# Gate over sum of the first block's attention: in the turn of the probabilities, by a diagonal from ScalarE

## The chip, the cores and the metric

The kernel runs on one core of one Trainium2 chip. The metric is the device time of the whole execution in microseconds, as the median of repeated executions.

## The reference

The reference is two transformer blocks behind one another, for one sequence of 256 tokens of width 1024, all in float32. The first block has two layers. In each, eight heads attend in three branches: over 15 compressed keys, over selected blocks of keys (here all causal ones), and over a window. Each branch has its own softmax and its own gate per token and head:

```
def masked_softmax(s, mask):
    ...
    p = jnp.exp(s - m)
    return p / jnp.maximum(jnp.sum(p, axis=-1, keepdims=True), jnp.finfo(jnp.float32).tiny)
...
        p_c = masked_softmax(s_c, mask_c)
        o_c = jnp.einsum('bqkgn,bnkd->bqkgd', p_c.astype(v_cmp.dtype), v_cmp)
...
        return gc[..., 0:1] * o_c + gc[..., 1:2] * o_s + gc[..., 2:3] * o_w
```

Beside the attention each layer has a causal convolution over 31 taps with a layer norm. Behind it comes a dense feed-forward part in layer 0 and eight experts in layer 1. The second block has two layers with a sliding-window attention and a neighbourhood attention.

## The kernel before

The kernel is written engine by engine: each engine has its own list of instructions, and semaphores order them against one another. Weights come through a ring of slots by DMA.

The first block's attention works in 12 batches per layer (`first_batches`): two tiles of 128 tokens, two groups of four heads, three branches. In each tile and group the branches come in the order compressed (15 keys), selected, window; these two have 128 keys for the first tile of tokens and 256 for the second. Batches 0, 3, 6 and 9 are thus the compressed ones. A batch's four heads lie beside one another in `prob`, which holds four batches.

For batch i the work is this. TensorE computes the scores (`scores`, L1013). VectorE takes them with mask and negated scale and gets their extreme (`shift`, L2187). ScalarE computes the exponentials in place and their sums (`exp`, L1833). VectorE computes one over the sum times the gate, four numbers per token (`shares`, L2225 to L2232), and multiplies the probabilities of each head by its number (L2236). TensorE turns blocks of 128 by 128 probabilities by transposes into a bank `pt` (`turn`, L932), four blocks to a bank; a batch of 256 keys fills two. VectorE copies the even bank to `probT` (`take_even`, L2250), ScalarE the odd one (`take_odd`, L1823). TensorE multiplies values and turned probabilities into `po` (`output`, L1061), where the three branches add up, and VectorE takes the result (`result`, L2265).

The lists are staggered. TensorE's goes: output of i-1, turn of i, scores of i+3, one tile of weights of the second block's modulation (`ada_tiles`, L910, now and then L925). For batches 5 and 9 sums of the convolution follow (L1698). VectorE's goes: shift of i+2, even copy of i, result of i-1 after every third batch, shares of i+1, then pieces of the convolution (`conv_beside`). ScalarE's goes: odd copy of i with the exponentials of i+2. Ahead of batch 0's turn TensorE multiplies 30 taps of the convolution (L1551), for which ScalarE had made diagonals out of the identity (L1955). Turning by a diagonal also stands elsewhere: `turn_tokens` (L940) turns and scales x with one matmul per block.

The second block's attention uses the same functions with `gate` being None: there the sums are applied to the output instead, and the order of ScalarE's signal `probT_odd` (L1866) concerns it too.

Of the kernel before, what the change touches and what calls it, by code (L numbers as in the profile page):

```python
# [20 lines left out]
ALU = mybir.AluOpType  # L21
ACT = mybir.ActivationFunctionType
AX = mybir.AxisListType

P = 128
# [226 lines left out]
def build(nc, a, out):  # L252
    ctx = ExitStack()
    with ctx:
# [284 lines left out]
        choice = work[:, 1024:1056].rearrange("p (t c e) -> p t c e", t=QT, c=2)  # L539
        turned_in = prob[0:32, 0:2 * P]  # L540
        diagonals = biasb[:, 0:DIAGONALS * P].rearrange("p (s n) -> p s n", s=DIAGONALS)
        glog = small[:, 0:QT * 24].rearrange("p (t n) -> p t n", t=QT)
        head_roots = small[:, 64:88].rearrange("p (t h) -> p t h", t=QT)
        w2v = w2[:, :].rearrange("p (l w d) -> p l w d", l=2, w=2)
# [327 lines left out]

        @block.tensor
        def _(pe):
            waited = {}
            due = counter(waited)
            pos = {"tile": 0, "t": 0}
            moe_loads = [0] * SLOTS
# [52 lines left out]
            def transpose(dst, src, n=P):  # L931
                return pe.transpose(dst, src, ident[0:n, 0:n])  # L932
# [49 lines left out]
            def attention(batches, layer1=False, mods=0, beside=None, conv=None, behind_sums=False, meanwhile=None,  # L982
# [37 lines left out]
                def turn(i):  # L1020
                    b = batches[i]
                    if b.gate is not None:
                        pe.wait_ge(prob_ready, due("prob_ready"))
                    for t_ in range(b.nkc):
                        blocks = [divmod(n, b.nkc) for n in range(4 * t_, 4 * t_ + 4)]
                        if b.gate is None:
                            t, filled = turn_into(i * b.nkc + t_), even_filled
                        else:
                            t, filled, uses, emptied = bank()
                            pe.wait_ge(emptied, uses)  # L1030
                        for n, (j, kc) in enumerate(blocks):
                            if b.gate is None and kc == 0:
                                pe.wait_ge(exp_done, exps[i] + j + 1)
                            w = min(P, b.nk - kc * P)
                            o = b.prob_at(i, j) + kc * P
                            ins = transpose(t[0:w, n * P:n * P + P], prob[:, o:o + w])
                            if n == 0:
                                behind(ins)

                        ins.then_inc(odd_filled if t_ % 2 else filled, 1)  # L1040
# [716 lines left out]
        def _(act):  # L1757
# [51 lines left out]
            def exps(batches, mods_beside=0, conv=None):  # L1809
                last = len(batches) - 1  # L1810
                order = turn_order(passing_bank()) if batches[0].gate is None else None

                def take_odd(i, t_):
                    b = batches[i]
                    act.wait_ge(odd_filled, due("odd_filled"))
                    if b.gate is None:
                        bk = order[(i * b.nkc + t_) % 3]
                        src, emptied = turn_bank[bk], turn_free[bk]
                    else:
                        bk = passing_bank()  # L1820
                        src, emptied = pt[bk], bank_emptied[bk]
                    w = min(P, b.nk)
                    act.activation(probT[0:w, t_ * 512:t_ * 512 + 512], src[0:w, :], ACT.Copy)\  # L1823
                       .then_inc(odd_copied, 1)
                    act.wait_ge(odd_copied, due("odd_copied"))
                    act.sem_inc(emptied, 1)

                def exp(i, j):
                    b = batches[i]
                    if j == 0:  # L1830
                        act.wait_ge(shifted, due("shifted"))
                    o = b.prob_at(i, j)
                    act.activation(prob[:, o:o + b.nk], prob[:, o:o + b.nk], ACT.Exp, scale=-1.0,  # L1833
                                   bias=den[:, 8 + (i % 4) * 4 + j:9 + (i % 4) * 4 + j],
                                   accum_out=den[:, 24 + (i % 4) * 4 + j:25 + (i % 4) * 4 + j]).then_inc(exp_done, 1)
                    if b.sink and j == 3:
                        v = den[:, 40 + (i % 4) * 4:44 + (i % 4) * 4]
                        act.activation(v, v, ACT.Exp).then_inc(exp_done, 1)

                def copy_shares(i):  # L1840
                    act.wait_ge(output_done, due("output_done"))
                    if batches[i].gate is None:
                        act.activation(chunks[:, 0:S], po[:, S:2 * S], ACT.Copy).then_inc(shares_copied, 1)

                for j in range(4):
                    exp(0, j)
                for j in range(4):
                    exp(1, j)
                if conv is not None:
                    o = COL["conv_b"] + CC * conv + TENSOR_CHANNEL  # L1850
                    act.wait_ge(conv_multiplied, (conv + 1) * TAPS)
                    act.activation(y[:, TENSOR_CHANNEL, :], po[:, S:2 * S], ACT.Identity, bias=colA[:, o:o + 1])\
                       .then_inc(conv_taken, 1)
                lead = batches[0].ahead
                for i, b in enumerate(batches):
                    if i and batches[i - 1].gate is None:
                        copy_shares(i - 1)
                    todo = [j for j in range(4) if 1 < i + lead <= last]
                    for t_ in range(1, b.nkc, 2):
                        take_odd(i, t_)  # L1860
                        if todo:
                            exp(i + lead, todo.pop(0))
                    while todo:
                        exp(i + lead, todo.pop(0))
                    if b.nkc > 1:
                        act.sem_inc(probT_odd, 1)  # L1866
                    if i < mods_beside:
                        mod_rows(1)
                    if conv is not None and i == CONV_SUMS[0] + 2:

                        act.wait_ge(conv_stage, due("conv_stage"))
                        act.activation(y2, y, ACT.Square).then_inc(conv_squared, 1)
                if batches[last].gate is None:
                    copy_shares(last)
                else:
                    due("output_done", sum(b.gate == 2 for b in batches))
# [158 lines left out]
        def _(ve):  # L2035
# [11 lines left out]
            def go(ins):  # L2047
                chain[0] += 1
                ins.then_inc(vector_chain, 1)
# [117 lines left out]
            def attention(batches, beside=None, into=hTv, conv=None, around_shares=None, meanwhile=None):  # L2167
# [49 lines left out]
                def shares(i):  # L2217
# [9 lines left out]
                    if b.gate is None:  # L2227
# [3 lines left out]
                    g = free(glog[:, b.qt, 3 * h0 + b.gate:3 * h0 + b.gate + 1], [[3, 2], [12, 2]])  # L2231
                    link(ve.tensor_tensor(den_.rearrange("p (s t) -> p s t", s=2),  # L2232
                                          den_.rearrange("p (s t) -> p s t", s=2), g, ALU.mult))
                    for j in range(4):
                        o = b.prob_at(i, j)
                        go(ve.tensor_scalar(prob[:, o:o + b.nk], prob[:, o:o + b.nk], den_[:, j:j + 1], None, ALU.mult))  # L2236
                    tell(prob_ready)

                def take_even(i, t_):
                    b = batches[i]  # L2240
# [938 lines left out]
```

## Time and profile before

| | |
|---|---|
| median of 3 runs | 2737.92 us (2737.26 to 2740.18) |
| profiled execution | 2743.33 us |
| its span | 2741.4 us |
| granted TensorE clock, mean | 0.989 |

In the profile PE is TensorE's matmuls, PEld its weight loads, DVE is VectorE, ACT ScalarE, and a q behind a name is the engine's sequencer. A matmul in float32 shows as two instructions, a transpose as one. A number in brackets behind a timeline row is the idle time ahead of it and what ended it. An operand such as 128*15 128x128 is the stationary tile and the moving one. PEclk is the granted clock as a share of 2.4 GHz.

### The profile page before, as it was taken

How to read it: one execution, taken by the hardware profiler on the slowest of the kernel's cores; microseconds unless marked ns; L12 is line 12 of the kernel's file. 1: busy time of each engine (PE TensorE's matmuls, PEld its weight loads, DVE VectorE, ACT ScalarE, POOL GpSimd, SP SyncE). 2: the span in 40 equal slices, each digit the busy share in tenths (PEclk: the TensorE clock that was granted, in tenths of full speed). 3: DMA queues.
4: the chain of work that ended last, by engine and by line, in shares of the span. 5: the costliest groups of instructions: out<-in, count | busy, mean ns of one | idle time of the engine just before them, and what ended most of it. 6: DMA issues, size and time to landing. Idle time of an engine off the chain costs nothing.

```text
span 2741.4 us, 48517 instructions
## 1 busy us (share of the span) xinstructions
PE 2639.1 (96%) x20537; PEld 1656.5 (60%) x20537; DVE 1197.7 (44%) x2895; ACT 442.7 (16%) x1054; POOL 108.2 (4%) x154
## 2 busy tenths in 40 slices
PE   8899999989899999999999998999979999999998
PEld 7659984865333233232332386699458967876993
DVE  3855675474110110110110166467655665344675
ACT  1231000133011010110110113200041001132000
POOL 1000000000100000000000011000000000050001
PEclk9999999999999999999999999999999999999999
DMA  7556555855999999999999946245504554232552
GB/s 224 175 182 206 169 170 183 269 167 197 338 418 419 417 416 411 410 419 406 408 420 410 413 153 108 70 154 170 172 14 154 170 172 135 77 85 70 169 170 93
DMA packets 234112, 642.91 MB, mean 235 GB/s; under 512 B 15673, under 2 KB 149185, under 8 KB 203056
## 3 DMA queue, kind: packets, MB, share of 16 engines
q1 hardware_dynamic: 225968, 616.89, 60.8%
q0 software_dynamic: 7264, 21.56, 3.5%
q8 instruction: 164, 2.69, 0.4%
q10 hardware_dynamic: 672, 1.41, 0.1%
q14 instruction: 44, 0.36, 0.0%
HBM read 626.73 MB, written 13.08 MB: 233 GB/s over the span
## 4 chain that ended last, share of the span: by engine, by line
PE 89%; DVE 6%; DMA 2%; issue 1%; POOL 1%; ACT 0%; DVEq 0%; ACTq 0%; POOLq 0%
PE pacc L1194 14%; PE pacc L1268 10%; PE pt L961 10%; PE pacc L1285 7%; PE pt L1268 7%; PE pt L1194 6%; PE pacc L1232 6%; PE pada L1294 4%; PE po L1268 3%; PE pacc L1135 3%; PE pt L1232 3%; PE pt L1173 2%; PE pt L1680 2%; PE pacc L1115 2%; PE po L1232 1%; DVE prob L2187 1%
## 5 line engine op out<-in xcount | busy, mean ns | idle before, releaser
L2527 DVE TENSOR_TENSOR gateb<-kT,pt 128x512 f32<-128x512 f32 (+1 forms) x32 | 19.9, 621 | 534.5 <-PE pt L1268 533.8
L1268 PE MATMUL pacc<-ring,bigc 128*32 128x512 f32 (+1 forms) x1920 | 188.3, 550 | 1.1 <-DVEq L2518 1.1
L961 PE MATMUL pt<-ring,hT 128*128 128x256 f32 x832 | 184.4, 381 | 0.0
L961 PEld LDWEIGHTS pt<-ring,hT 128*128 128x128 f32 x832 | 156.9, 190 | 25.6 <-issue 5.2
L1194 PE MATMUL pacc<-probT,prob 128*128 128x128 f32 x1440 | 170.6, 275 | 0.0
L1194 PEld LDWEIGHTS pacc<-probT,prob 128*128 128x128 f32 x1440 | 165.6, 192 | 0.0
L1285 PE MATMUL pacc<-ring,bigc 128*32 128x512 f32 x1280 | 151.2, 592 | 0.0
L1268 PE MATMUL pt<-ring,bigc 128*32 128x512 f32 (+1 forms) x1280 | 140.7, 560 | 8.2 <-DMA ring<-in_moe_w_up 8.2
L1232 PE MATMUL pacc<-prob,chunks 128*128 128x512 f32 x282 | 136.4, 592 | 0.0
L1268 PEld LDWEIGHTS pacc<-ring,bigc 128*32 128x32 f32 x1920 | 58.8, 110 | 127.2 <-issue 124.9
L2313 DVE TENSOR_TENSOR prob<-ring 128x512 f32<-128x512 f32 x86 | 59.5, 692 | 154.8 <-PE pacc L1194 108.5
L1833 ACT ACTIVATE prob<-prob,den 128x256 f32<-128x256 f32 (+3 forms) x192 | 99.1, 517 | 126.0 <-DVEq L2215 121.8
L2543 DVE COPY work<-pada 32x512 f32<-32x512 f32 x16 | 11.0, 688 | 220.1 <-PE pada L1294 219.8
L961 PE MATMUL pt<-ring,prob 128*128 128x256 f32 x448 | 98.2, 379 | 1.0 <-DVEq L2479 1.0
L1910 ACT ACTIVATE kT<-pacc 128x512 f32<-128x512 f32 (+1 forms) x48 | 26.1, 544 | 443.4 <-PE pacc L1268 443.4
L1285 PEld LDWEIGHTS pacc<-ring,bigc 128*32 128x32 f32 x1280 | 38.4, 110 | 97.2 <-issue 97.2
L1268 PEld LDWEIGHTS pt<-ring,bigc 128*32 128x32 f32 x1280 | 38.7, 111 | 95.6 <-issue 83.4
L1232 PEld LDWEIGHTS pacc<-prob,chunks 128*128 128x128 f32 x282 | 53.6, 190 | 67.4 <-issue 67.4
L961 PEld LDWEIGHTS pt<-ring,prob 128*128 128x128 f32 x448 | 84.8, 190 | 12.4 <-issue 1.1
L1194 PE MATMUL pacc<-hT,ring 128*128 128x128 f32 x736 | 89.7, 275 | 0.0
L1194 PEld LDWEIGHTS pacc<-hT,ring 128*128 128x128 f32 x736 | 85.9, 192 | 0.0
L1135 PE MATMUL pacc<-ring,hT 128*128 128x512 f32 x192 | 83.9, 593 | 1.8 <-DVEq L2299 1.8
(463 smaller groups left out, 4280.9 us busy)
## 6 DMA issues: line engine op xcount, KB each, us to landing
ring<-in_moe_w_down SPq DMA_DIRECT2D x80, 1024.0 KB, 17.5
ring<-in_w_gate_up SPq DMA_DIRECT2D x66, 1024.0 KB, 5.1
ring<-in_w_ada SPq DMA_DIRECT2D x48, 1024.0 KB, 5.3
ring<-in_moe_w_gate SPq DMA_DIRECT2D x48, 1024.0 KB, 8.5
ring<-in_moe_w_up SPq DMA_DIRECT2D x48, 1024.0 KB, 19.5
ring<-in_w_down SPq DMA_DIRECT2D x33, 1024.0 KB, 4.9
ring<-in_moe_w_gate SPq DMA_DIRECT2D x32, 768.0 KB, 15.0
ring<-in_moe_w_up SPq DMA_DIRECT2D x32, 768.0 KB, 12.8
```

Of the source, the lines that this page charges most:

```text
L961: ins = pe.matmul(t[:, q * 256:q * 256 + n], src[:, k, q * P:q * P + P], w[:, k, 0:n], start=(k == 0), stop=(k == KC - 1))
L1115: ins = pe.matmul(pacc[:, h * 512:h * 512 + 512], src[:, 2 * t + k, 0:P], w[:, k, h * 512:h * 512 + 512], start=(t == k == 0), stop=(t == ...
L1135: ins = pe.matmul(pacc[:, o:o + 512], src[:, kc, q * P:q * P + P], w[:, k, h * 512:h * 512 + 512], start=(kc == 0), stop=(kc == KC - 1))
L1173: ins = pe.matmul(pt[cc][:, j * S + lo:j * S + lo + P], tiles[j][:, k, cc * P:cc * P + P], half(k, q), start=(k == 0), stop=(k == KC - 1))
L1194: ins = pe.matmul(bank_[:, o:o + P], left(k), right(k), start=(k == 0), stop=(k == 3))
L1232: ins = pe.matmul(down_bank[m][:, 0:512], left[m], right[m], start=(g == 0), stop=(g == groups - 1), skip_group_check=True)
L1268: ins = pe.matmul(into[32 * j:32 * j + 32, 0:w].rearrange("p (t n) -> p t n", n=2 * 32), hcurv[:, kc, 32 * g:32 * g + 32], strip_columns(t ...
L1285: ins = pe.matmul(down_main[32 * j:32 * j + 32, :], actT[:, 2 * t + k, 32 * g:32 * g + 32], w[:, k, 512 * h:512 * h + 512], start=(t == k ...
L1294: ins = pe.matmul(down_rest[32 * j:32 * j + 32, :], actT[:, 2 * t + k, 32 * g:32 * g + 32], w[:, k, 512:1024], start=(t == 0), stop=last, ...
L1680: ins = pe.matmul(t[:, h * S + lo:h * S + hi], w[:, k, h * P:h * P + P], hTv[:, k, lo:hi], start=(k == 0), stop=(k == KC - 1))
L1833: act.activation(prob[:, o:o + b.nk], prob[:, o:o + b.nk], ACT.Exp, scale=-1.0, bias=den[:, 8 + (i % 4) * 4 + j:9 + (i % 4) * 4 + j], accu ...
L2313: go(ve.tensor_tensor(s1, a21, a22, ALU.add))
```

## The change

In the first block's attention VectorE no longer multiplies the probabilities. Having computed gate over sum it signals `roots_ready`. ScalarE then makes four diagonals of 128 by 128, the identity times the head's number for each token, into the tile `gateb`, free at that time (two sets, in turn), and signals `prob_ready`. TensorE turns each block with a matmul against its head's diagonal instead of a transpose. ScalarE's diagonals of batch i+1 stand between its odd copy of batch i and the exponentials of batch i+2. Its signal `probT_odd` moves ahead of the exponentials that are left, which holds for the second block's attention too.

```diff
+        share_turner = gateb[:, :].rearrange("p (b j n) -> p b j n", b=2, j=4)
...
-            waited = {}
+            waited = {"roots_ready": 2 * len(first_batches())}
...
-                            ins = transpose(t[0:w, n * P:n * P + P], prob[:, o:o + w])
+                            if b.gate is None:
+                                ins = transpose(t[0:w, n * P:n * P + P], prob[:, o:o + w])
+                            else:
+                                ins = pe.matmul(t[0:w, n * P:n * P + P], prob[:, o:o + w], share_turner[:, i % 2, j, :],
+                                                start=True, stop=True)
...
+                def share_diagonals(i):
+                    act.wait_ge(roots_ready, due("roots_ready"))
+                    for j in range(4):
+                        ins = act.activation(share_turner[:, i % 2, j, :], ident, ACT.Copy,
+                                             scale=den[:, 24 + (i % 4) * 4 + j:25 + (i % 4) * 4 + j])
+                    ins.then_inc(prob_ready, 1)
...
                 for j in range(4):
                     exp(1, j)
+                gated = batches[0].gate is not None
+                if gated:
+                    share_diagonals(0)
...
                     for t_ in range(1, b.nkc, 2):
                         take_odd(i, t_)
-                        if todo:
+                        if todo and not gated:
                             exp(i + lead, todo.pop(0))
+                    if b.nkc > 1:
+                        act.sem_inc(probT_odd, 1)
+                    if gated and i < last:
+                        share_diagonals(i + 1)
                     while todo:
                         exp(i + lead, todo.pop(0))
-                    if b.nkc > 1:
-                        act.sem_inc(probT_odd, 1)
...
                     link(ve.tensor_tensor(den_.rearrange("p (s t) -> p s t", s=2),
                                           den_.rearrange("p (s t) -> p s t", s=2), g, ALU.mult))
-                    for j in range(4):
-                        o = b.prob_at(i, j)
-                        go(ve.tensor_scalar(prob[:, o:o + b.nk], prob[:, o:o + b.nk], den_[:, j:j + 1], None, ALU.mult))
-                    tell(prob_ready)
+                    ve.sem_inc(roots_ready, 1)
```

## Rows read from the trace of the kernel before

**Rows 1.** The page of the profile: busy time by engine, and the chain by engine.
```profile
PE 2639.1 (96%) x20537; PEld 1656.5 (60%) x20537; DVE 1197.7 (44%) x2895; ACT 442.7 (16%) x1054; POOL 108.2 (4%) x154
...
PE 89%; DVE 6%; DMA 2%; issue 1%; POOL 1%; ACT 0%; DVEq 0%; ACTq 0%; POOLq 0%
```
**Rows 2.** Windows: start:end, length, busy us of the engines, PEclk, DMA share, GB/s.
```profile
116.00:181.00 65.00, 57.00 (x546) 39.06 (x546) 47.55 (x211) 26.87 (x108) 0.00 (x0) 0.94 0.53 180
586.00:651.00 65.00, 58.71 (x547) 40.19 (x547) 47.62 (x211) 27.13 (x108) 0.00 (x0) 0.90 0.56 183
158.00:162.00 4.00, 3.89 (x20) 2.69 (x24) 2.86 (x16) 1.87 (x9) 0.00 (x0) 0.57 0.20 79
606.00:612.00 6.00, 6.00 (x41) 3.78 (x41) 3.56 (x24) 3.14 (x16) 0.00 (x0) 0.50 0.56 174
132.00:136.00 4.00, 1.55 (x24) 0.83 (x12) 2.84 (x19) 1.27 (x8) 0.00 (x0) 1.00 0.92 320
602.00:606.00 4.00, 1.37 (x21) 0.65 (x11) 3.17 (x19) 1.54 (x9) 0.00 (x0) 0.94 0.49 177
```
**Rows 3.** TensorE's timeline: start us, length us, engine, line, instruction, operands, count.
```profile
126.34 0.60 PE L932 MATMUL pt<-const,prob 128*15 128x128 f32 x4
...
139.14 0.61 PE L932 MATMUL pt<-const,prob 128*15 128x128 f32 x4 [0.66 <-DVEq L2057]
...
143.27 0.66 PE L932 MATMUL pt<-const,prob 128*128 128x128 f32 x4 [0.15 <-DVEq L2057]
...
179.07 1.09 PE L1061 MATMUL po<-probT,big 128*64 128x128 f32 x16 [0.73 <-DVEq L2291]
...
596.89 0.60 PE L932 MATMUL pt<-const,prob 128*15 128x128 f32 x4
...
649.00 1.09 PE L1061 MATMUL po<-probT,big 128*64 128x128 f32 x16 [0.52 <-DVEq L2291]
```
**Rows 4.** VectorE's timeline in layer 0's attention.
```profile
140.38 0.68 DVE L2250 COPY probT<-pt 15x512 f32<-15x512 f32 x1 [0.24 <-DVE den L2187]
...
142.28 0.87 DVE L2236 TENSOR_SCALAR prob<-prob,den 128x128 f32<-128x128 f32 x4
...
151.74 1.22 DVE L2911 SCALAR_TENSOR_TENSOR bigc<-pt,bigc 128x1024 f32<-128x1024 f32 x1 [0.98 <-PE pt L1698]
```
**Rows 5.** The chain in order of time: start us, its time on the chain, what.
```profile
147.12 0.59 PE pt L932 x4
147.71 1.06 PE pacc L1013 x8
148.78 1.00 PE pada L910 x16
...
163.88 1.02 PE pt L932 x8
...
201.89 1.78 PE pacc L940 x16
```
**Rows 6.** VectorE by line in 116 to 181; the chain by line, 126:181 and 596:651.
```profile
L2236 DVE TENSOR_SCALAR prob<-prob,den 128x15 f32<-128x15 f32 (+2 forms) x48 | 10.6, 287 | 0.4
...
by line: DVE prob L2236 10.2%; PE pt L932 10.2%; PE pacc L1013 9.5%; PE pada L910 9.1%; PE po L1061 7.9%; issue 7.8%; DVE probT L2250 7.6%; PE pt L1698 7.0%; DVE prob L2187 6.7%; DVE bigc L2774 4.0%; DVE bigc L2921 3.2%; DVE hT L2265 2.4%; 
...
by line: PE pt L932 11.4%; PE pada L910 10.7%; DVE prob L2236 10.6%; PE po L1061 8.7%; PE pacc L1013 7.9%; issue 7.0%; PE pt L1698 7.0%; DVE probT L2250 6.3%; DVE prob L2187 4.3%; DVE bigc L2774 4.0%; ACT prob L1833 3.6%; DVE bigc L2921 3.2
```
**Rows 7.** ScalarE: its longest wait in 116 to 181, two lines, one timeline piece.
```profile
ACT prob L1833 <- DVEq L2215: 22.1, 8, 4.3
...
L1955 ACT ACTIVATE biasb<-const,convw x62: 384/390/402, 52.1 to 563.0; 128x128 f32<-128x128 f32 x62
...
52.12 4.77 ACT L1955 ACTIVATE biasb<-const,convw 128x128 f32<-128x128 f32 x16
...
L1833 ACT ACTIVATE prob<-prob,den x28: 291/492/508, 140.3 to 170.0; 128x256 f32<-128x256 f32 x16, 128x15 f32<-128x15 f32 x8, 128x128 f32<-128x128 f32 x4
```
**Rows 8.** TensorE's timeline in the second block's first attention.
```profile
1688.41 0.66 PE L1061 MATMUL po<-probT,big 128*64 128x128 f32 x8 [1.04 <-ACTq L1866]
```

## The prediction

> **What bounds the kernel now.** I read the page's busy shares and its chain first. TensorE is busy for 96% of the span and carries 89% of the chain that ended last, VectorE 6% [rows 1]. So VectorE time is worth something only where the chain runs through it. The change sits in the two stages in which the first block's attention runs, once per layer. The windows of these stages come next: in 65 us each, TensorE is busy 57.0 and 58.7 us, VectorE 47.6, ScalarE 26.9 and 27.1 [rows 2]. No engine is full, so the order of work decides. I then followed TensorE's timeline from one turn of the probabilities (L932) to the next. There are 12 batches per layer, numbered 0 to 11; 0, 3, 6, 9 have 15 keys, 1, 2, 4, 5 have 128, the others 256. In layer 0 the first turn starts at 126.34 and the last output at 179.07, in layer 1 at 596.89 and 649.00 [rows 3]. With the last output's 1.09 that is 53.8 and 53.2 us. The steps below are differences of the 24 turn starts of this view, of which only these are shown.
>
> Two mechanisms fill these stages. Through batches 1 to 4 TensorE waits: the step from turn 3 to turn 4 is 4.13 [rows 3], the one before it 3.55. They are VectorE's loop (scores taken, copy, result, sums, multiplications), and its multiplications are what TensorE waits for: those of batch 4 start at 142.28, last 0.87, and the turn starts at 143.27 [rows 3, 4]. From batch 7 on TensorE itself sets the step: turn 1.02, scores 1.06, weights of the modulation 1.00 [rows 5] and an output of the same eight blocks, 1.02. That makes 4.10, and the step from turn 7 to turn 8 in layer 1 is 4.11. There VectorE's work is covered.
>
> **What is removed.** VectorE loses 48 multiplications per layer, 10.6 us, and about 0.1 us of settling per batch. Only half lies on the path: their line has 10.2% of the chain over 55 us in layer 0 and 10.6% in layer 1 [rows 6], 5.6 and 5.8 us, in the steps into turns 2 to 5, 7 and 11.
>
> **What is added on ScalarE.** 48 diagonals per layer. The same form stands in the trace: 128x128 out of the identity, Copy with a scale column, 390 ns, and 16 of them in 4.77 us, so (4.77 - 0.39) / 15 = 0.29 from start to start [rows 7]. Four take 3 x 0.29 + 0.39 = 1.27 us. ScalarE waits 22.1 us in layer 0's stage for VectorE's shifted scores [rows 7], so 12 x 1.2 = 14 us fit into its idle time. But they are not off the path: TensorE cannot turn until the diagonals exist, and they cannot start until reciprocal and gate are done.
>
> **What is added on TensorE.** A transpose is one instruction per block, a matmul in float32 two. Eight transposes go by in 1.02 us, four in 0.59. The nearest row for the new turn has exactly its operands (128x128 stationary, 128 columns of a diagonal moving): 16 instructions for 8 blocks, 1.78 us [rows 5]. So a turn of four blocks costs about 0.90 instead of 0.59 (+0.31) and of eight 1.78 instead of 1.02 (+0.76). The page Perfetto Trace Analysis of the Trainium skill, section Transposes, says that a logical transpose should be a transpose and not a standard matmul; these rows agree with it, 222 against 128 ns a block. For a stationary of 15 columns I take 0.90 too. Bounds: no dearer than a transpose if the loads hid it all (nothing), 0.36 per four blocks if a start-up as that of four transposes (0.59 against half of 1.02) comes on top. Per layer it is 8 turns of four blocks and 4 of eight: 8 x 0.31 + 4 x 0.76 = 5.5 us.
>
> **The new ring.** The batch step can't be shorter than this ring: turn of the first bank until it has drained 1.10 (7 starts of 0.11 and a last one of 0.27, 0.04 to VectorE), copy 0.69 [rows 4], gap 0.24, reciprocal and gate 0.38, hop 0.11, diagonals 1.27, hop 0.08. That is 3.87 us; the gaps and hops are those between the same neighbours in VectorE's timeline. A result in it (batches 3, 6, 9) adds 0.66, a batch of 15 keys next 0.20. The taking of the scores, 1.2 us for 128 keys with its gaps, which was part of VectorE's loop, now lies beside the diagonals. So 1.2 and the 0.9 of multiplications leave the loop, and turn and diagonals, 2.4 us, come into it.
>
> The second ring is ScalarE's: the exponentials of batch i+2 now wait behind the diagonals of i+1. Diagonals 1.27, four exponentials of 256 columns 4 x 0.49 = 2.0 [rows 7] (now and then a row of the modulation, 0.4, behind them), reciprocal, gate and hops 0.6: 3.9 us, level with the first ring. For batches of 256 keys ScalarE also copies the odd bank before the diagonals: 1.35 + turn 1.95 + 0.04 + copy 0.60 + 0.12 = 4.06. Moved past these is only the increment for the odd half (now ahead of the exponentials, in the second block too). There TensorE waited for it once, 1.04 us [rows 8], and the wait ended 0.25 behind the copy that it stands for: I take nothing, with 1 us of gain as the bound.
>
> **The sum.** Steps between turn starts, old (layer 0 / layer 1) to new, each new one the larger of TensorE's own work and the rings:
> 0 to 2: 9.25 / 8.88 to 8.87. VectorE's convolution taps (2.59 us) lie between; only the earlier start of these counts and it is spent on the diagonals.
> 2 to 3: 3.55 / 6.07 to 4.07 (ring + 0.20).
> 3 to 4: 4.13 / 3.77 to 4.53 (ring + 0.66).
> 4 to 5: 3.78 / 3.51 to 4.09 / 3.87 (TensorE: turn 0.90, scores 1.06, modulation 0.54 + 1.00, output 0.59 / ring).
> 5 to 6: 5.17 / 5.16 to 5.48 (TensorE, + 0.31).
> 6 to 7: 5.89 / 5.89 to 6.06. VectorE is late here through the convolution's 1.22 us piece [rows 4]; multiplications of 1.15 go, diagonals of 1.27 and a hop come.
> 7 to 8: 5.70 / 4.11 to 4.88 (TensorE: 1.78 + 1.06 + 1.00 + 1.02, rounded up for a hop).
> 8 to 9: 4.66 / 4.12 to 5.42 / 4.88 (the same, in layer 0 with 0.54 of modulation).
> 9 to 10: 4.48 / 4.48 to 4.84 (TensorE).
> 10 to 11: 3.29 / 3.51 to 4.06 / 4.34 (ScalarE's copy ring / TensorE).
> 11 to the end of the output: 3.92 / 3.70 to 3.90.
> Sums: 53.8 / 53.2 to 56.2 / 55.7, so + 2.4 and + 2.5, together + 4.9 us.
>
> All new terms are at the granted clock of 1.00. The old steps are not: at 158 to 162 the granted clock is 0.57, and at 606 to 612 it is 0.50, the lower of the two levels, 1.2 GHz, the second one after 4 us in which TensorE was busy for 1.37 [rows 2]. These two spells cost the old kernel 5.70 - 4.11 = 1.6 us (turn 7) and 6.07 - 3.55 = 2.5 (turn 2). If both come again they cost the new one 1.8 and 2.7, longer because the slowed turn is longer: + 9.4 us. Against their coming: the idle time between turns 1 and 2 shrinks from some 2.5 us to 1.9, as the longer turns fill it. For: the idle time between turns 6 and 7 stays (2.0 and 0.6), and shorter idle pieces of 0.9 now stand in each step of the first half. I count half of the 4.5: + 7 us.
>
> The profiled execution took 2743.3 us for a span of 2741.4, the median of the runs is 2737.9. Transfers are 2% of the chain [rows 1], so no late weights behind the stages take up the delay, and it goes through to the end: 2737.9 + 7 = 2745 us.
>
> **The rivals.** (a) As forecast, rings and TensorE both cost: + 4 to + 11, 2742 to 2749. Chance 0.60; of it 0.10 lies under the bound below, since + 5.5 us is 0.2%, about what a measurement of this kernel can tell from no change.
> (b) The slow spells vanish in both layers, because TensorE now has work where it idled: + 4.9 or less, with a moved wait or a start-up saved down to 0: 2738 to 2743. For it speaks the idle time that shrinks; against it that layer 0 had much the same idle time ahead of turn 2 (busy 1.55 of 4 us) at a clock of 1.00 [rows 2], so that idle time alone doesn't decide. Chance 0.20. The page TensorE: Matmul & The Clock Gate of the Trainium skill, Part 4, says that transposes do not count as TensorE being busy for the clock; by that the swap to matmuls favours (b). No row here shows transposes alone, so this stays open.
> (c) Faster: the multiplications were the path and the diagonals hide. If ScalarE's 1.27 were covered, the steps into turns 2 to 5 and 7 would fall towards what TensorE does itself (3.14 to 4.1 us), by about 0.7 us in ten steps, 7 us, and with the vanished spells 4 more; the steps that TensorE sets grow by 0.31 + 0.76 + 0.76 + 0.36 = 2.2 us a layer all the same. 2737.9 - 7 - 4 + 4 = 2731. It decides from a ring under 3.5 us, which asks for four diagonals in 0.9. The rows say 1.27. Chance 0.07.
> (d) More idle pieces bring more slow spells, one or two of 2 to 3 us in each layer above the old ones, or ScalarE's ring slips by 0.3 us in each step: + 12 to + 17, 2750 to 2755. Chance 0.13.
>
> **The numbers.** 2745 us. The range leaves out (c), and the upper half of (d): 2738 to 2752; for (a) alone 2742 to 2749. Slower by over 0.2%: 0.50 of (a) and 0.13 of (d), 0.63. Within: 0.10 of (a) and most of (b), 0.29. Faster: 0.08.
>
> **What would show it.** In the profile after: turns on L932's successor with 8 instructions for four blocks, 0.9 us from start to the next group, and 1.78 for eight; diagonals of 0.39, 0.29 apart, starting 0.1 us behind VectorE's gate product, and TensorE starting under 0.1 us behind the fourth. Steps of 4.07 and 4.53 into turns 3 and 4, and 4.88 from 7 to 8. The stages from first turn to last output: 56 us each at a full clock. The chain should lose the multiplications and hold the diagonals in their place. The prediction is wrong if turn steps fall under 3.6 us, if a turn of eight blocks takes near 1.1, or if the clock stays at 1.00 in both stages and the total still moves by more than 5 us.

## The result and the profile after

The changed kernel takes 2747.56 us (median of 9 runs, 2745.16 to 2751.97), the kernel before 2739.49 (9 runs, 2734.07 to 2745.77): ratio 1.0031, 95% interval 1.0022 to 1.0039, so 8 us slower.

The page's busy times and chain after, to be set against [rows 1]:

```profile
PE 2650.5 (97%) x20665; PEld 1693.2 (62%) x20665; DVE 1174.7 (43%) x2799; ACT 471.0 (17%) x1150; POOL 108.2 (4%) x154
...
PE 89%; DVE 5%; DMA 3%; POOL 1%; issue 1%; ACT 1%; SPq 0%; DVEq 0%; ACTq 0%; POOLq 0%
```

TensorE has 128 instructions more (one for each of 64 blocks in each layer), VectorE 96 fewer and is 23 us less busy, ScalarE has 96 more and is 28 us busier. Busy time went from an engine with room to one with more room, and TensorE, which had none, got 11 us more.

The two stages of the first block's attention are now these windows (columns as in [rows 2]), each stretched to where its stage ends:

```profile
116.00:183.00 67.00, 61.64 (x600) 44.60 (x598) 36.41 (x154) 40.03 (x154) 0.00 (x0) 0.97 0.52 174
586.00:659.00 73.00, 66.31 (x615) 48.56 (x615) 39.44 (x172) 42.61 (x157) 0.00 (x0) 0.92 0.55 176
```

TensorE's timeline holds the size of the loss. First turn and last output of each layer, as in [rows 3], two short turns, two of eight blocks with the scores behind the first, and the one turn that ran at a low clock:

```profile
125.31 1.05 PE L1040 MATMUL pt<-gateb,prob 128*15 128x128 f32 x8
...
138.26 1.05 PE L1040 MATMUL pt<-gateb,prob 128*15 128x128 f32 x8 [0.75 <-ACT gateb L1848]
139.24 0.62 PE L1014 MATMUL pacc<-kcT,qT 64*128 64x15 f32 x8
...
142.63 1.16 PE L1040 MATMUL pt<-gateb,prob 128*128 128x128 f32 x8 [0.55 <-ACT gateb L1848]
143.72 1.13 PE L1014 MATMUL pacc<-kT,qT 64*128 64x256 f32 x8
...
163.67 2.05 PE L1040 MATMUL pt<-gateb,prob 128*128 128x128 f32 x16
165.65 1.14 PE L1014 MATMUL pacc<-kT,qT 64*128 64x256 f32 x8
...
181.27 1.09 PE L1066 MATMUL po<-probT,big 128*64 128x128 f32 x16
...
599.37 1.05 PE L1040 MATMUL pt<-gateb,prob 128*15 128x128 f32 x8
...
632.30 3.54 PE L1040 MATMUL pt<-gateb,prob 128*128 128x128 f32 x16 [0.55 <-ACT gateb L1848]
...
656.08 1.09 PE L1066 MATMUL po<-probT,big 128*64 128x128 f32 x16
```

From first turn to the end of the last output it is 57.05 us in layer 0 and 57.80 in layer 1, against 53.82 and 53.20: + 3.23 and + 4.60, together + 7.8 us, which is about what the medians show. (The profiled spans themselves differ by 2.6 us only, mostly because all that follows layer 1's attention took 2086.8 us in this profile and 2091.3 in that of before. A second profile of the kernel before has 2085.2 there: that part varies by itself.)

A turn holds TensorE for 0.98 us with 15 keys (138.26 to 139.24), 1.09 with four full blocks (142.63 to 143.72) and 1.98 with eight (163.67 to 165.65), against 0.54, 0.59 and 1.02 in the kernel before.

One round of the ring, on VectorE and ScalarE, ahead of the turn at 142.63; it starts with the drained bank of the turn at 138.26:

```profile
139.34 0.68 DVE L2264 COPY probT<-pt 15x512 f32<-15x512 f32 x1 [1.39 <-PE pt L1040]
140.17 0.43 DVE L2279 COPY hT<-po 128x256 f32<-128x256 f32 x1
140.83 0.18 DVE L2243 RECIPROCAL den<-den 128x4 f32<-128x4 f32 x1 [0.24 <-DVE hT L2279]
141.04 0.17 DVE L2249 TENSOR_TENSOR den<-den,small 128x4 f32<-128x4 f32 x1
...
141.30 1.28 ACT L1848 ACTIVATE gateb<-const,den 128x128 f32<-128x128 f32 x4 [1.56 <-DVEq L2251]
```

Who waits here: VectorE 1.39 us for TensorE's turn, ScalarE 1.56 for VectorE, TensorE 0.55 for ScalarE. In the kernel before the same copy followed VectorE's own work after 0.24 us [rows 4]; now the three take turns. Over the stage this becomes, in the waits of 116 to 183:

```profile
ACT gateb L1848 <- DVEq L2251: 17.3, 9, 4.3
DVE probT L2264 <- PE pt L1040: 16.4, 10, 3.0
```

The chain by line, 125 to 183 and 599 to 658, to be set against [rows 6]:

```profile
by line: PE pt L1040 24.9%; ACT gateb L1848 11.1%; PE pada L911 10.3%; PE po L1066 7.4%; PE pacc L1014 7.3%; PE pt L1703 6.7%; DVE probT L2264 6.0%; issue 5.7%; DVE bigc L2788 3.8%; DVE prob L2204 3.2%; DVE hT L2279 2.3%; DVE bigc L2925 2.1
...
by line: PE pt L1040 27.0%; ACT gateb L1848 10.9%; PE pada L911 10.1%; PE po L1066 8.0%; DVE probT L2264 7.1%; PE pt L1703 6.5%; issue 6.2%; PE pacc L1014 5.4%; DVE bigc L2788 3.7%; DVE prob L2204 3.2%; DVE hT L2279 2.2%; DVE bigc L2925 2.1
```

In layer 0 the diagonals have 0.111 x 58 = 6.4 us of the chain, where the multiplications had 5.6. The turns went from 0.102 x 55 = 5.6 us to 0.249 x 58 = 14.4.

The steps between turn starts, all from the timelines (bold: a slow spell of TensorE's clock falls into it):

| step | before, layer 0 / 1 | predicted | after, layer 0 / 1 |
|---|---|---|---|
| 0 to 2 | 9.25 / 8.88 | 8.87 | 8.81 / 8.81 |
| 2 to 3 | 3.55 / **6.07** | 4.07 | 4.14 / 4.14 |
| 3 to 4 | 4.13 / 3.77 | 4.53 | 4.37 / 4.37 |
| 4 to 5 | 3.78 / 3.51 | 4.09 / 3.87 | 4.28 / 3.93 |
| 5 to 6 | 5.17 / 5.16 | 5.48 | 5.67 / 5.66 |
| 6 to 7 | 5.89 / 5.89 | 6.06 | 6.02 / 6.02 |
| 7 to 8 | **5.70** / 4.11 | 4.88 | 5.07 / **6.56** |
| 8 to 9 | 4.66 / 4.12 | 5.42 / 4.88 | 5.61 / 5.07 |
| 9 to 10 | 4.48 / 4.48 | 4.84 | 4.78 / 4.78 |
| 10 to 11 | 3.29 / 3.51 | 4.06 / 4.34 | 4.23 / 4.39 |
| 11 to end | 3.92 / 3.70 | 3.90 | 4.07 / 4.07 |

### The profile page after: what moved, and what is told of

It is laid out like the page before. It is cut to its first block, busy times and chain, and to the rows that moved or that the text cites. A ratio compares the mean times of both kernels' runs of the same rounds, so it can differ in the third digit from the quotient of the medians.

```text
span 2744.0 us, 48773 instructions
## 1 busy us (share of the span) xinstructions
PE 2650.5 (97%) x20665; PEld 1693.2 (62%) x20665; DVE 1174.7 (43%) x2799; ACT 471.0 (17%) x1150; POOL 108.2 (4%) x154
## 4 chain that ended last, share of the span: by engine, by line
PE 89%; DVE 5%; DMA 3%; POOL 1%; issue 1%; ACT 1%; SPq 0%; DVEq 0%; ACTq 0%; POOLq 0%
PE pacc L1199 14%; PE pacc L1273 10%; PE pt L962 10%; PE pacc L1290 7%; PE pt L1273 6%; PE pt L1199 6%; PE pacc L1237 6%; PE pada L1299 4%; PE pacc L1140 3%; PE po L1273 3%; PE pt L1237 3%; PE pt L1178 2%; PE pt L1685 2%; PE pacc L1120 2%; PE po L1237 1%; DVE prob L2204 1%
## 5 line engine op out<-in xcount | busy, mean ns | idle before, releaser
L1273 PEld LDWEIGHTS pacc<-ring,bigc 128*32 128x32 f32 x1920 | 63.6, 110 | 122.6 <-issue 118.1
L1290 PEld LDWEIGHTS pacc<-ring,bigc 128*32 128x32 f32 x1280 | 42.5, 110 | 93.7 <-issue 91.3
## 6 DMA issues: line engine op xcount, KB each, us to landing
ring<-in_moe_w_down SPq DMA_DIRECT2D x80, 1024.0 KB, 17.3
```

The costliest lines, as they stand in the source:

```text
L1273: ins = pe.matmul(into[32 * j:32 * j + 32, 0:w].rearrange("p (t n) -> p t n", n=2 * 32), hcurv[:, kc, 32 * g:32 * g + 32], strip_columns(t ...
L1290: ins = pe.matmul(down_main[32 * j:32 * j + 32, :], actT[:, 2 * t + k, 32 * g:32 * g + 32], w[:, k, 512 * h:512 * h + 512], start=(t == k ...
```

## The experiments

**1. The matmul turn alone.** The kernel before, VectorE still multiplying, the turn as a matmul against the plain identity.

```diff
-                            ins = transpose(t[0:w, n * P:n * P + P], prob[:, o:o + w])
+                            if b.gate is None:
+                                ins = transpose(t[0:w, n * P:n * P + P], prob[:, o:o + w])
+                            else:
+                                ins = pe.matmul(t[0:w, n * P:n * P + P], prob[:, o:o + w], ident,
+                                                start=True, stop=True)
```

> The kernel before with one part of the change alone: the turn is a matmul against the plain identity, VectorE still multiplies. In the changed kernel a turn of four blocks takes 1.09 us to the next group and of eight 1.98, against 0.59 and 1.02. Theory (both TensorE and the ring cost): TensorE sets the steps into turns 5, 6, 8, 9, 10 and partly 11, so these grow by 0.5 + 0.5 + 0.96 + 0.96 + 0.44 and some 0.5, about 3.8 us a layer, + 7 to + 8 us in all; turns 2, 3, 4, 7 stay where they are. Rival (the ring alone costs, the matmuls are hidden beside VectorE): under + 2 us. Clock rival: matmuls instead of transposes keep the clock at 1.00 in both stages, which takes up to 4 us off either.

Measured: 2747.41 us, ratio 1.0034 (1.0021 to 1.0047), + 9 us: all of the change's cost, with none of its other parts. Its stages are 56.75 and 57.38 us. TensorE's timeline at turn 7 shows the same 1.98 from the turn to the scores:

```profile
159.81 2.05 PE L1039 MATMUL pt<-const,prob 128*128 128x128 f32 x16 [0.42 <-DVEq L2061]
161.79 1.14 PE L1013 MATMUL pacc<-kT,qT 64*128 64x256 f32 x8
```

The steps that VectorE sets did not move in layer 0: 5.41, 3.55, 4.13 and 5.89 for the steps behind turns 1, 2, 3 and 6, as before. Those that TensorE sets have the values of the changed kernel: 4.28, 5.67, 5.07, 5.61, 4.78.

**2. The ring alone.** The changed kernel with transposes: diagonals are made and waited for, and not used.

```diff
-                            if b.gate is None:
-                                ins = transpose(t[0:w, n * P:n * P + P], prob[:, o:o + w])
-                            else:
-                                ins = pe.matmul(t[0:w, n * P:n * P + P], prob[:, o:o + w], share_turner[:, i % 2, j, :],
-                                                start=True, stop=True)
+                            ins = transpose(t[0:w, n * P:n * P + P], prob[:, o:o + w])
...
-                        go(ve.tensor_copy(dst, src))
+                        go(ve.tensor_scalar(dst, src, 1.0 / 128, None, ALU.mult))
```

> The changed kernel with the turn by transposes: ScalarE still makes the diagonals and TensorE still waits for them, but does not use them. Leaves out: the probabilities are not scaled by gate over sum (the result is multiplied by 1/128 instead, in the instruction that copied it), so the output is not the reference's. Theory: the ring falls from 3.87 to about 3.5 us (first bank 0.6 instead of 1.1), which is what VectorE's loop was, and the steps that TensorE sets are those of before: within 2 us of before. Rival (the wait for ScalarE's diagonals is the whole cost): + 6 us or more, as the changed kernel.

Measured: 2740.76 us, ratio 1.0007 (0.9995 to 1.0018), 2 us over before, with an interval that reaches from - 1 to + 5. The exchange of multiplications for diagonals, by itself, costs nothing that can be told from the total. Layer 0, with the same slow spell at turn 7 as before, is even 1.4 us shorter (52.42). Its step behind turn 1 falls from 5.41 to 4.53, as VectorE comes to its taps and scores earlier, the one behind turn 2 rises from 3.55 to 3.64, the one behind 3 falls from 4.13 to 3.94. TensorE waits for ScalarE there instead of VectorE:

```profile
134.41 0.66 PE L933 MATMUL pt<-const,prob 128*128 128x128 f32 x4 [1.18 <-ACT gateb L1844]
138.05 0.61 PE L933 MATMUL pt<-const,prob 128*15 128x128 f32 x4 [0.75 <-ACT gateb L1844]
141.99 0.66 PE L933 MATMUL pt<-const,prob 128*128 128x128 f32 x4 [0.55 <-ACT gateb L1844]
```

Layer 1 is 57.90 us, 4.7 longer than in the profile of before, and there the clock is low behind turn 2 for three steps (5.32, 6.00 and 4.72 us, where layer 0 has 3.64, 3.94 and 3.93) and again around turn 7:

```profile
606.60 1.94 PE L911 MATMUL pada<-ring,cond 128*32 128x256 f32 x16
...
609.52 1.03 PE L933 MATMUL pt<-const,prob 128*15 128x128 f32 x4
```

The granted clock, averaged over each execution, is 0.9866 in the mean of this run's 12 executions and 0.9887 in that of the 18 of before beside them, so more low clock goes with this variant. The total is therefore a balance of shorter steps and more time at the low clock, and not a proof that nothing changed.

**3. Neither multiplications nor diagonals.** What the multiplications cost in the kernel before.

```diff
-                    for j in range(4):
-                        o = b.prob_at(i, j)
-                        go(ve.tensor_scalar(prob[:, o:o + b.nk], prob[:, o:o + b.nk], den_[:, j:j + 1], None, ALU.mult))
-                    tell(prob_ready)
+                    ve.sem_inc(prob_ready, 1)
...
-                        go(ve.tensor_copy(dst, src))
+                        go(ve.tensor_scalar(dst, src, 1.0 / 128, None, ALU.mult))
```

> The kernel before without VectorE's 96 multiplications and with nothing in their place; the turn by transposes waits for VectorE's gate product alone. Leaves out the scaling by gate over sum (1/128 in the copy of the result instead), so the output is not the reference's. It prices the multiplications on the path. Chain reading: 5.6 and 5.8 us, - 11 us at most. My reading by steps: turns 2, 3, 4 come 0.7 to 0.9 earlier, turn 7 by 1.15, turn 11 by 0.25, then TensorE sets them: - 3.5 us a layer, - 7 us. Rival (TensorE sets the pace anyway): within 2 us of before.

Measured: 2730.35 us, ratio 0.9967 (0.9955 to 0.9979), - 9 us (forecast: - 7); its stages are 49.35 and 50.10 us, 7.6 less than before. The chain's 11.4 us for their line was the upper bound, and most of it was there to be had: the steps behind turns 1, 2 and 6 in layer 0 are 3.29, 2.98 and 5.41, against 5.41, 3.55 and 5.89.

```profile
128.62 0.66 PE L932 MATMUL pt<-const,prob 128*128 128x128 f32 x4
131.91 0.66 PE L932 MATMUL pt<-const,prob 128*128 128x128 f32 x4
134.89 0.61 PE L932 MATMUL pt<-const,prob 128*15 128x128 f32 x4
```

From this run to run 2 the total rises by 10 us, all that the missing multiplications had given. Not all of it is the diagonals' own time: in layer 0, with the same slow spell in both, the stage grows by 3.1 us (49.35 to 52.42), and of layer 1's 7.8 some 4.5 are the low clock behind turn 2 (16.04 us for three steps that take 11.51 in layer 0).

**4. The diagonals twice.** The changed kernel; each batch's four diagonals are made once more ahead of the real ones.

```diff
+        spare = sb("spare", [P, 496])
...
                     act.wait_ge(roots_ready, due("roots_ready"))
+                    for j in range(4):
+                        act.activation(spare[:, j * 124:j * 124 + 124], ident[:, 0:124], ACT.Copy,
+                                             scale=den[:, 24 + (i % 4) * 4 + j:25 + (i % 4) * 4 + j])
```

> The changed kernel with each batch's diagonals made twice on ScalarE, the first time into a spare tile (124 of 128 columns), so 1.15 us more ahead of each turn. Theory (the diagonals are in the ring): the steps into turns 2, 3, 4, 7, 10, 11 grow by about 1.1, that into 5 by 0.8, into 8 by 0.3: about 7.5 us a layer more, + 15 us over the changed kernel, + 23 us over before. Rival (ScalarE has room, 22 us of waiting in the stage, and the diagonals are hidden): as the changed kernel, + 8 us.

Measured: 2765.19 us, ratio 1.0096 (1.0082 to 1.0111), + 26 us, and + 18 over the changed kernel. ScalarE and TensorE around turn 3:

```profile
137.93 1.26 ACT L1849 ACTIVATE spare<-const,den 128x124 f32<-128x124 f32 x4 [1.70 <-DVEq L2255]
139.10 1.26 ACT L1852 ACTIVATE gateb<-const,den 128x128 f32<-128x128 f32 x4
...
140.41 1.04 PE L1041 MATMUL pt<-gateb,prob 128*15 128x128 f32 x8 [1.90 <-ACT gateb L1852]
```

The real ones start 1.17 us later, and the steps behind turns 2 and 3 of layer 0 are 5.29 and 5.52 instead of 4.14 and 4.37: the whole 1.15 us arrives. ScalarE's idle time hides nothing here: in the changed kernel 17.3 of its 27 us of idle time in the stage end only with VectorE's gate product. The total is 3 us above the forecast of + 23. The profile has low clocks behind turns 4 and 7 of layer 0 (steps of 6.96 and 7.30 us) and behind turn 2 of layer 1 (6.01), where the changed kernel has one in all, so a part of the + 18 is clock. Of the last one this row, a turn that takes 1.05 us at the full clock, is the end:

```profile
626.27 1.89 PE L1041 MATMUL pt<-gateb,prob 128*15 128x128 f32 x8
```

**5. The moved signal alone.** The kernel before with the signal for the odd half ahead of the remaining exponentials.

```diff
-                    while todo:
-                        exp(i + lead, todo.pop(0))
                     if b.nkc > 1:
                         act.sem_inc(probT_odd, 1)
+                    while todo:
+                        exp(i + lead, todo.pop(0))
```

> The kernel before with the signal for the odd half moved ahead of the remaining exponentials, and nothing else. Theory: the signal follows the issue of the exponentials and not their end, so moving it is worth nothing: within 2 us of before (0.1%). Rival: the second block's attention gains where TensorE waited for it, - 1 us and more, which this measurement could tell only from - 3 us on.

Measured: 2738.98 us, ratio 1.0001 (0.9992 to 1.0010). Nothing that can be told. The trace of the kernel before shows the reason. ScalarE's sequencer gave the first of these signals at 160.8 us, while the four exponentials that stand ahead of it in the list ran on to 161.8; and in the whole program TensorE waited for this signal once, 1.0 us:

```profile
L1866 ACTq EVENT_SEMAPHORE  x32: 17/17/17, 160.8 to 2493.1; - x32
...
161.50 0.29 ACT L1833 ACTIVATE prob<-prob,den 128x15 f32<-128x15 f32 x1
```

**6. Half of the diagonals on VectorE.** The changed kernel; VectorE makes two diagonals behind its signal, ScalarE two.

```diff
-                    for j in range(4):
+                    for j in (2, 3):
                         ins = act.activation(share_turner[:, i % 2, j, :], ident, ACT.Copy,
...
                     ve.sem_inc(roots_ready, 1)
+                    for j in (0, 1):
+                        go(ve.tensor_scalar(share_turner[:, i % 2, j, :], ident, den_[:, j:j + 1], None, ALU.mult))
+                    tell(prob_ready)
...
-                        pe.wait_ge(prob_ready, due("prob_ready"))
+                        pe.wait_ge(prob_ready, due("prob_ready", 2))
```

> The changed kernel with two of each batch's four diagonals made by VectorE and two by ScalarE, side by side. Theory: the ring shortens by the two starts of 0.29 that ScalarE no longer makes, less where VectorE's own two (0.5 us behind its gate product) are the later ones, so by about 0.5 us in the steps that the ring sets (into turns 2, 3, 4, 7, 11): 2.5 us a layer, 5 us less than the changed kernel, + 3 us over before. Turns stay at 1.09 and 1.98. Rival (only TensorE's longer turns cost): no different from the changed kernel, + 8 us.

Measured: 2743.04 us, ratio 1.0017 (1.0008 to 1.0026), + 5 us, 4 less than the changed kernel (forecast: 5 less; the two intervals touch). The steps behind turns 2, 3 and 6 of layer 0 are 3.55, 3.87 and 5.44, each 0.5 to 0.6 under the changed kernel's, while those that TensorE sets are unchanged (4.28, 5.66, 5.61). The two halves run side by side:

```profile
137.51 0.69 ACT L1848 ACTIVATE gateb<-const,den 128x128 f32<-128x128 f32 x2 [1.70 <-DVEq L2251]
137.57 0.48 DVE L2253 TENSOR_SCALAR gateb<-const,den 128x128 f32<-128x128 f32 x2
...
138.25 1.05 PE L1040 MATMUL pt<-gateb,prob 128*15 128x128 f32 x8 [0.16 <-ACT gateb L1848]
```

**7 and 8. Multiplications in place, shared out.** Transposes stay; ScalarE multiplies one head (run 7) or two (run 8) of the four in place, ahead of its exponentials.

```diff
+                    for j in (3,):
+                        o = batches[i].prob_at(i, j)
+                        ins = act.activation(prob[:, o:o + batches[i].nk], prob[:, o:o + batches[i].nk], ACT.Copy,
+                                             scale=den[:, 24 + (i % 4) * 4 + j:25 + (i % 4) * 4 + j])
+                    ins.then_inc(prob_ready, 1)
...
-                    for j in range(4):
+                    ve.sem_inc(roots_ready, 1)
+                    for j in range(3):
```

> The kernel before (multiplications in place, turn by transposes) with the multiplication of one of the four heads moved to ScalarE, ahead of its exponentials. Theory: only what shortens VectorE's loop without lengthening the turn gains: 0.22 to 0.29 us in the steps that VectorE sets (into turns 2, 3, 4, 7 and partly 11), about 1 to 1.5 us a layer, - 2 to - 3 us in all. Rival (ScalarE's hop and its exponentials behind it cost what is saved): within 1 us of before.

> As the run with one head on ScalarE, with two of four heads there. Theory: VectorE's loop loses 0.44 to 0.57 us in the same steps, as long as ScalarE's two (0.1 hop, a start of 0.2 to 0.3, then 0.39 to 0.49) are ready before the loop comes round: 2 us a layer, - 4 us in all. Rival: the hop decides, TensorE waits for ScalarE's second head 0.7 to 0.9 us behind the gate product, nearly as long as for VectorE's four: within 2 us of before.

Measured: 2738.99 us and 2739.00 us, both with ratio 1.0001 (0.9992 to 1.0010). Neither beats the kernel before, and my theory of 2 to 4 us is not borne out. With two heads single steps did shorten (4.75 instead of 5.41 behind turn 1 of layer 0, 3.32 instead of 3.55, 3.93 instead of 4.13), but the stages stayed at 53.39 and 53.45 us, since the profile has more slow steps (6.39 and 6.13 behind turns 6 and 7 of layer 0, 5.61 and 5.64 behind turns 2 and 3 of layer 1). All executions, not only the profiled ones, say the same: the mean granted clock of the 11 of run 8 is 0.9863 and of the 11 of run 7 0.9875, against 0.9892 for the 33 of before beside them. (Run 5, which changes nothing that can be timed, has 0.9903, so 0.001 is noise.) The lower clock goes with these variants, and it took back what the shorter steps gave; why it falls more often in them is not shown.

**9. Transposes twice.** To separate TensorE's time from the kind of its instructions, each transpose of the first block's turns is issued twice.

```diff
+                            if b.gate is not None:
+                                behind(transpose(t[0:w, n * P:n * P + P], prob[:, o:o + w]))
                             ins = transpose(t[0:w, n * P:n * P + P], prob[:, o:o + w])
```

> The kernel before with each transpose of the first block's turns issued twice into the same place, so that a turn keeps TensorE for about as long as the matmuls do (8 x 0.128 = 1.02 us and about 0.07 for four blocks, 2.05 for eight) with no matmul in it. Theory (TensorE's longer turns are the whole price): as the run with matmuls alone, + 8 to + 9 us. Clock rival (transposes don't count as work for TensorE's clock, so the matmuls had spared the kernel one or two slow spells): two or three spells at 1.2 GHz in the profile as in the kernels with transposes, against one in those with matmuls, and + 11 us or more.

Measured: 2744.49 us, ratio 1.0018 (1.0009 to 1.0027), + 5 us, with stages of 56.40 and 56.85 us, 0.4 and 0.5 under run 1's. That is less than the + 8 to + 9 of the theory, whose lower end lies outside the interval (+ 2 to + 7). A turn of four blocks holds TensorE for 1.02 us and of eight for 1.90, so 0.07 and 0.08 less than the matmuls. With those of before (0.59 for 4 transposes, 1.02 for 8, 1.90 for 16) this gives 0.11 us per transpose, the same as per instruction of a matmul, and about 0.14 to hand over. The steps follow the time that a turn holds TensorE, whatever the instruction is. Of the total, 3 us under run 1's, the stages explain 1, and the two intervals overlap (1.0009 to 1.0027 and 1.0021 to 1.0047), so whether matmuls cost anything beyond their time stays open. The profile has one slow spell and not three, and the total is under run 1's and far from + 11: the clock rival falls in the form that I gave it.

**10 and 11. Both kernels profiled again,** for the spells.

> The changed kernel, profiled once more for its slow spells. The profiles so far show one spell in each of the three kernels with matmul turns, at turn 7. If the matmuls or the shorter idle time hold the clock at turn 2 of layer 1, that step is 4.1 us again; if it was chance, it can be 6 us and more.

> The kernel before, profiled once more for its slow spells. In the profiles so far the step from turn 2 to turn 3 of layer 1 was slow (5.6 to 6.1 us) in before and in three variants that keep transposes and multiplications. If that goes with the kernel, it is about 6 again; if it is chance, it can be 3.6.

Measured: 2747.3 and 2740.2 us, one run each. The changed kernel has two spells now, at turn 7 of both layers (steps of 7.41 and 6.62 instead of 5.07), and none at turn 2. The kernel before has three: turn 7 of layer 0 (5.69) and turns 2 and 7 of layer 1 (6.07, 6.95). Its TensorE timeline in layer 1, and the windows beside it:

```profile
606.02 1.11 PE L932 MATMUL pt<-const,prob 128*128 128x128 f32 x4 [0.77 <-DVEq L2057]
...
630.48 1.97 PE L932 MATMUL pt<-const,prob 128*128 128x128 f32 x8 [0.28 <-DVEq L2057]
```

```profile
633.00:637.00 4.00, 4.00 (x34) 1.99 (x32) 2.58 (x12) 2.30 (x10) 0.00 (x0) 0.55 0.00 0
606.00:612.00 6.00, 5.98 (x40) 3.89 (x40) 3.71 (x24) 2.89 (x15) 0.00 (x0) 0.50 0.56 178
```

Stage lengths, both profiles of each: before 53.82 + 53.20 and 53.78 + 56.08, after 57.05 + 57.80 and 59.57 + 57.87. The means are 108.4 and 116.1 us, 7.7 apart, with one pair of profiles + 7.8 and the other + 7.6.

## Why the prediction was right, step by step

The forecast was 2745 us, + 7; measured 2747.56 against 2739.49, + 8. Rival (a) holds. The size is in part luck: the longer steps were taken 1.4 us too small and what the clock gives back 0.7 to 0.9 too small, and the two misses go against each other (below).

**TensorE's term was the right one, and a little too small.** I took 0.90 and 1.78 us for a turn from the row of `turn_tokens`; measured are 0.98, 1.09 and 1.98. The pace in the turn was right, 0.11 per instruction. Missing was the handover to the group behind, 0.19 us beyond that pace when the turned block is 128 wide and 0.09 when it is 15 wide. The transposes' own figures held one of 0.14 (0.10 for 15 keys), and the row of `turn_tokens` none. I had named a start-up as the upper bound (0.36 per four blocks) and did not take it; the measured + 0.50 lies above that bound too. (By the numbers it was made of, 0.31 + 0.08, the bound would have been 0.39.) The steps 7 to 8 and 8 to 9 show it undiluted: 5.07 and 5.61, predicted 4.88 and 5.42. Per layer the turns take 4 x 0.44 + 4 x 0.50 + 4 x 0.96 = 7.6 us more, where the prediction had 5.5; not all of it is on the path, and the turn of batch 9 adds only 0.30 to its step.

**That both TensorE and the ring cost was half right.** Run 1 has the whole cost without the ring, run 2 nearly none with it. The ring as worked out was good to 0.2 us (4.14 and 4.37 measured, 4.07 and 4.53 predicted), and runs 4 and 6 show that it sets these steps. In layer 0 its cost of 0.59 and 0.24 us is half paid back by the 0.44 of the steps up to turn 2. In layer 1 the steps from turn 2 to turn 5 grow by 0.57 (at a full clock), 0.60 and 0.42, and only 0.07 comes back. But a part of this is again the longer turn, which stands in the ring: with transposes in it (run 2) layer 0's step behind turn 2 is 3.64 and not 4.14. Set against run 1, which has the longer turns and VectorE's multiplications, the changed kernel's stages are longer by 0.30 and 0.42 us, and the medians do not differ. So diagonals in place of multiplications cost under 1 us on top of the longer turns. Most of what is lost is lost in the steps that TensorE sets: in layer 0 0.50 in each of 4 to 5 and 5 to 6, 0.95 in each of 8 to 9 and, at a full clock, 7 to 8, and 0.30 in 9 to 10. The step 10 to 11, 3.29 to 4.23, holds both the longer turn and ScalarE's copy ring.

**The clock.** Of the 4.5 us that the two spells would cost in the new kernel I counted half, by a guess. The profile after has one spell (1.5 us) against two. At an equal clock the loss in the two profiles is (57.05 - 52.23) + (56.31 - 50.70) = 10.4 us, if the steps 5.70, 6.07 and 6.56 are replaced by 4.11, 3.57 (an estimate from layer 0's 3.55) and 5.07. The second pair of profiles gives 10.4 again, with spells of 6.9 us before and 4.1 after. The prediction had 4.9 + 4.1 = 9.0 us at an equal clock. So the longer steps cost 1.4 us more than predicted, and the change got 2.6 and 2.8 us back from the clock where I had 1.9.

Whether that belongs to the matmuls is open. At turn 2 of layer 1 the step was slow in both profiles of before and in runs 2, 5, 7, 8 and 9 (5.3 to 6.1 us), all with transposes, and in neither profile of after nor in runs 1 and 6, all four with matmuls. But in run 3, with transposes, it was not, 3.36, and in run 4, with matmuls, it was, 6.01. TensorE's idle time between turns 1 and 2 sorts the profiles nearly as well: 2.05 to 2.63 us in the seven slow ones with transposes, 1.69 in run 4 (with another 1.15 just ahead of turn 1), against 0.93 in run 3 and 1.53 to 1.65 in the changed kernel and run 6; run 1, at 2.11 and not slow, is the exception, and layer 0 of the kernel before has 2.45 and no fall. For turn 7 the spell came and went with either kind of instruction.

Rival (b) asked for both spells to vanish, which they didn't. The page TensorE: Matmul & The Clock Gate of the Trainium skill, Part 4, says that transposes don't count as TensorE being busy in the way that matmuls do. The runs don't bear that out: with the transposes doubled run 9 has one spell as run 1 has, and its 11 executions have a mean granted clock of 0.9899, not lower than the 0.9889 of the 15 of before beside them.

**The rivals.** (c), the faster one, wanted the multiplications off the path and the diagonals covered. The first half was true: run 3 puts 9 us on them. The second was false: in run 4 the 1.15 us of further diagonals arrives whole in the steps that the ring sets. (d) is excluded by the interval (+ 6 to + 11 us).

**Nothing of the second block.** Moving the signal was costed at nothing, and run 5 measures nothing.

## What to carry to other kernels

A scaling that is folded into a turn is not free on TensorE: in float32 the matmul is two instructions of 0.11 us where the transpose is one of them, and if TensorE sets the pace anywhere in the loop, that is the price. Before work is moved to the engine with the most idle time, ask where that idle time lies: most of ScalarE's was ahead of the value that the new work needs, and the diagonals came whole into TensorE's wait. And price the removed work and the added work by one run each; here the first was worth 9 us, the diagonals took 10 and the longer turns 9, and the change shows + 8. Such prices do not simply add up, and each should be read with the granted clock beside it: in runs 2, 7 and 8 more time at the low clock took back what shorter steps had given.

## What the runs showed of the hardware that was not expected

Per instruction a transpose of 128x128 in float32 is no faster than one of the two instructions of a matmul, 0.11 us. The handover to the next group comes on top: with turned blocks 128 wide 0.14 us behind transposes and 0.19 behind matmuls, with blocks 15 wide 0.10 and 0.09.

TensorE's granted clock falls to its lower level, 1.2 GHz, at the same few places of this program in some executions and not in others. The first turn of eight blocks took 2.05 us or 3.54 in the two layers of one execution, behind idle pieces of 1.05 and 0.55 us in the slow case and 1.59 and 0.55 in the other. So here the longer idle time was the one without a fall.
